# Block 0 of a hybrid decoder layer: ScalarE's C and D tables and key masks placed behind its copies for block 1, TensorE's third and fourth C tile placed earlier

### Which function is being tuned?

```python
def hybrid_layer(x, ...):
    h = rms_norm(x, g_pre_mix)
    q, k, v, g, gk_lr, u = jnp.split(h @ w_in, cuts, axis=-1)
    lg = log_sigmoid(gk_lr @ w_gk2 + b_gk) / 16.0          # key gate
    ...                                                    # GLA: 4 heads, chunked, causal:
    def step(S, xs):
        att = jnp.where(causal, jnp.einsum('bhtd,bhsd->bhts', q_i, k_i), 0.0)
        o = jnp.einsum('bhts,bhsv->bhtv', att, v_i) + jnp.einsum('bhtd,bhdv->bhtv', q_i, S)
        S = jnp.exp(bl_i[..., 0, :])[..., None] * S + jnp.einsum('bhsd,bhsv->bhdv', ke_i, v_i)
    ...                                                    # S5: 32 groups, 64 complex states each:
    bu = einsum('blgj,gnj->blgn', u, B_bar)
    h_s5 = associative_scan(combine, (a_bar, bu))
    y = Re(einsum('gjn,blgn->blgj', C, h_s5)) + d_skip * u
    y5 = rms_norm(gelu(y) * sigmoid(gelu(y) @ w_s5_glu))
    x = x + rms_norm(concat([o_gla, y5]) @ w_o, g_post_mix)
    h = rms_norm(x, g_pre_ffn)
    return x + rms_norm((silu(h @ w_gate) * (h @ w_up)) @ w_down, g_post_ffn)
```

### What does the change do?

On ScalarE, START2 (four `CAT` multiplications and eight `DG` multiplications) moves from 2 to 9.5 and the first two `kmask` groups of block 0 from 7 to 13.5. On TensorE, in block 0 alone, C tiles 2 and 3 move from 9 and 13 to 5 and 8.5. No operation is added, dropped or altered.

```diff
         def MIDS(b):                                  # TensorE
             for ft in range(4):
-                yield (3.5, 3.6, 9, 13)[ft]
+                yield (3.5, 3.6, 5, 8.5)[ft] if b.first else (3.5, 3.6, 9, 13)[ft]
                 bk = take("v", "C", b.idx, ft)
...
         def START2():                                 # ScalarE
-            yield 2
+            yield 9.5
             a.wait_ge(*T.at("CA"))
             a.wait_ge(*T.at("dlo"))
...
                         a.mul(kendm[q % 2][:, i, :], kendT[:, 0, :, :].rearrange("p r x -> p (r x)"),
                               col1[:, 4 * q + i:4 * q + i + 1]).then_inc(*T.up("act_mid", ("kendm", q)))
-                yield 7
+                yield 13.5
                 kmask(0)
                 kmask(1)
```

### What does the profiler show before the change?

One profiled execution on the slowest core, in us unless ns is written; L12 is line 12 of the kernel. 1 busy time (PEld: TensorE's weight loads), 2 busy tenths in 40 slices (PEclk: granted clock), 3 DMA queues, 4 the chain that ended last, 5 costly groups with the idle time before them and its releaser, 6 DMA issues.

```text
span 1026.3 us, 18673 instructions; the slowest of 8 cores (1009.4 to 1026.3 us)
## 1 busy us (share of the span) xinstructions
PE 870.2 (85%) x6752; PEld 490.0 (48%) x6752; DVE 523.1 (51%) x883; ACT 487.8 (48%) x855; POOL 79.4 (8%) x149
## 2 busy tenths in 40 slices
PE   0457678898787979874989899999999999999986
PEld 0334455565555656542534444444444444444464
DVE  6666878888887868888123213321232212311131
ACT  5783666767667666546345522541245212311131
POOL 3003111111111111100004000000000000000000
PEclk9975889898998989886889999999999999999999
DMA  8726974383736545196806913200231003100220
GB/s 268 242 61 93 169 158 104 78 169 64 160 90 124 115 87 126 35 245 222 292 36 118 207 51 109 97 1 1 82 126 39 1 1 124 62 1 1 82 83 22
DMA packets 43197, 106.41 MB, mean 104 GB/s; under 512 B 5057, under 2 KB 18514, under 8 KB 41954
## 3 DMA queue, kind: packets, MB, share of 16 engines
q1 hardware_dynamic: 28994, 85.28, 26.1%
q0 software_dynamic: 14112, 19.93, 14.9%
HBM read 102.42 MB, written 34.23 MB: 133 GB/s over the span
## 4 chain that ended last, share of the span: by engine, by line
PE 69%; DVE 10%; ACT 9%; issue 7%; DMA 4%; SPq 0%; ACTq 0%; DVEq 0%
PE bankA L885 14%; PE bankV L885 14%; PE pairW L938 8%; PE pairO L938 7%; PE bankA L626 6%; PE bankV L626 3%; PE pairO L872 3%; PE pairW L872 3%; DMA wst<-w_in 2%; PE bankA L639 2%; DMA x1r<-x_scratch 1%; DVE tp L1597 1%; PE pairW L842 1%; PE pairW L852 1%; DVE X L1601 1%
## 5 line engine op out<-in xcount | busy, mean ns | idle before, releaser
L1691 DVE TENSOR_TENSOR actT<-sgt,bankV 128x512 bf16<-128x512 f32 (+1 forms) x110 | 66.5, 607 | 216.6 <-PE bankV L885 173.4
L1266 ACT ACTIVATE sgt<-bankA 128x512 f32<-128x512 f32 (+1 forms) x110 | 57.5, 533 | 165.0 <-PE bankA L885 153.1
L885 PE MATMUL bankA<-h2T,wgA 128*128 128x512 bf16 (+1 forms) x440 | 91.5, 351 | 7.1 <-ACT sgt L1266 7.1
L626 PE MATMUL bankA<-hT,win 128*128 128x256 bf16 (+3 forms) x648 | 83.4, 291 | 12.6 <-ACT vb L1063 6.2
L885 PE MATMUL bankA<-h2T,wgB 128*128 128x512 bf16 (+1 forms) x440 | 89.9, 347 | 2.9 <-ACT sgt L1266 2.9
L885 PE MATMUL bankV<-h2T,wuA 128*128 128x512 bf16 (+1 forms) x440 | 91.1, 350 | 0.8 <-DVE actT L1691 0.8
L885 PE MATMUL bankV<-h2T,wuB 128*128 128x512 bf16 (+1 forms) x440 | 89.9, 347 | 0.0
L626 PEld LDWEIGHTS bankA<-hT,win 128*128 128x128 bf16 (+1 forms) x648 | 65.2, 107 | 25.6 <-issue 15.0
L885 PEld LDWEIGHTS bankA<-h2T,wgA 128*128 128x128 bf16 x440 | 39.7, 98 | 49.3 <-issue 10.0
L885 PEld LDWEIGHTS bankV<-h2T,wuA 128*128 128x128 bf16 x440 | 40.1, 99 | 43.7 <-issue 3.1
L885 PEld LDWEIGHTS bankV<-h2T,wuB 128*128 128x128 bf16 x440 | 39.8, 98 | 41.5
(11 more groups left out here) (299 smaller groups left out, 1478.1 us busy)
## 6 DMA issues: line engine op xcount, KB each, us to landing
x_scratch<-xf SPq DMA_DIRECT2D x17, 512.0 KB, 4.1
x1r<-x_scratch SPq DMA_DIRECT2D x17, 512.0 KB, 5.7
x1o<-x_scratch SPq DMA_DIRECT2D x17, 512.0 KB, 4.2
wst<-w_in SPq DMA_DIRECT2D x8, 1032.0 KB, 9.0
xt<-xp SPq DMA_DIRECT2D x16, 512.0 KB, 7.2
xf<-xp SPq DMA_DIRECT2D x16, 512.0 KB, 11.9
yp<-ot SPq DMA_DIRECT2D x16, 512.0 KB, 2.9
wg_bf<-w_gate POOLq DMA_DIRECT2D x32, 176.0 KB, 9.9
```

Source lines behind the costliest of these rows:

```text
L626: ins = mm(bk[0:M, o0:o0 + ntb], lhsT=win[:, kt, c0:c0 + M], rhs=hT[:, kt, 0:ntb], start=kt == 0, stop=kt == 7)
L885: ins = mm(bk[:, 0:ng], lhsT=wt[half][:, kt, c0:c0 + 128], rhs=h2T[:, kt, 0:ng], start=kt == 0, stop=kt == 7)
L1266: actv(sgt[ff % 2][:, 0:ng], bank("a", "gate", gi, ff)[:, 0:ng], AF.Silu).then_inc(*T.up("act_ffn", ("free", "gate", gi, ff), ("sgt", gi, ...
L1691: tt(actT[:, ff, 0:ng], sgt[ff % 2][:, 0:ng], bank("v", "up", gi, ff)[:, 0:ng], ALU.mult).then_inc(*T.up("dve_ffn", ("free", "up", gi, ff) ...
```

### How long did it take before?

| | before |
|---|---|
| time, median of 3 runs (range) | 1030.54 us (1028.82 to 1031.08) |
| profiled execution, its own time | 1027.88 us |
| its span on the slowest core (core 0) | 1026.3 us |
| spans of the eight cores | 1009.4 to 1026.3 us |
| TensorE matmul busy | 870.2 us (85%) |
| VectorE busy | 523.1 us (51%) |
| ScalarE busy | 487.8 us (48%) |
| GpSimd busy | 79.4 us (8%) |
| chain that ended last, by engine | TensorE 69%, VectorE 10%, ScalarE 9%, issue 7%, DMA 4% |

### What was expected?

The prediction took ScalarE's order to bound the kernel where the change acts: waits of 4.90 and most of 3.40 us go, together 8.3, less 0.8 for VectorE, gives 7.5 us gain. Predicted: 1023.0 us, between 1019.0 and 1027.5 us.

### Faster or slower?

| | before | after |
|---|---|---|
| time, median (range) | 1030.13 us (1028.82 to 1031.08, 4 runs) | 1020.24 us (1017.89 to 1023.53, 4 runs) |
| profiled execution, its own time | 1027.88 us | 1023.53 us |
| its span on the slowest core | 1026.3 us (core 0) | 1021.9 us (core 1) |
| spans of the eight cores | 1009.4 to 1026.3 us | 1003.5 to 1021.9 us |
| TensorE / VectorE / ScalarE busy | 870.2 / 523.1 / 487.8 us | 870.6 / 522.5 / 488.2 us |

What follows compares the result with a forecast made beforehand.

Steps and rivals of the forecast that it cites:

- ScalarE's order bounds the stage: Block 1's input: tables ahead of the key copy and masks cost TensorE 4.90 and 3.40 us, together 8.30 us to gain.
- The price of 0.8 us: Ahead of the gate projection: the fourth C tile, moved forward, waits for VectorE to free a bank, an estimated 0.8 us.
- a forecast of 7.5: TensorE's gate projection: starts near 70 us instead of 77.56, from 8.3 − 0.8 = 7.5 us.
- the one from the gate projection to the end: State product near 76.5 us instead of 84.35; later stages, bound by TensorE, start earlier by the same 7.5 us.
- the tables and masks fit on ScalarE: ScalarE behind the input copies: gate copy ends near 77 instead of 79.9 us, its reader doesn't wait; masks fill idle time.
- The way to a slower kernel: TensorE's stops like that of 5.29 us come twice more: 10.6 − 7.5 = 3.1 us slower, 1033.6 us; chance slower 0.04.

### Why was the prediction right, and where its terms were off?

The main cause of the measured gain is ScalarE's order. Before, it worked 6.5 us on the C and D tables ahead of the key copy, which frees a PSUM bank (one of the banks that TensorE's products land in), and 3.5 us on masks between its copies of block 1's input. All distances below count on each core from the first C product, TensorE's first matmul for the four C tiles that feed the S5 scan; the state product is the matmul that takes the copied keys. With the two moves on ScalarE and nothing else, the state product of block 0 came at 10.69 us, as with the full change, against 18.71 us before (medians of eight cores).

- **That ScalarE's order bounds the stage** held. The prediction named two waits of TensorE, 4.90 us ahead of the transposes and 3.40 us ahead of the gate projection; both vanished. Each followed its own part: with the tables alone moved the state product came 5.3 us sooner, with the masks alone 3.1 us. Their sum, 8.5 us, is slightly more than the 8.0 us that both gave together; VectorE's passes, the next limit, explain at most a part of that, as the gate projection, which did not wait for them in these runs, shows most of it already (5.3 and 3.1 us alone, 8.1 us together). The Trainium skill, in "PSUM — Partial Sum Buffer" under "Engine vs sequencer instructions", says that ScalarE's queue is strictly first in, first out. The trace before agrees: the last key transpose ended at 63.98 us, and ScalarE copied its result only at 71.06 us, when the tables issued ahead of it were done.
- **The price of 0.8 us** for the C tiles moved forward, an estimate for which no row was named, was a mis-sized term: they wait 0.76 and 0.65 us for VectorE, 1.4 us together. On the profiled cores the gate projection still came 11.74 − 4.21 = 7.53 us earlier, for a forecast of 7.5. That match is partly luck: a third wait for ScalarE, of 0.24 us, went too, and the sixteen transposes of block 1's input took 1.65 us instead of 2.35 (the first eight of them after ran in 0.62 us, in a stretch with a granted clock of 0.89; the eight behind the long wait before took 1.17 us at 0.50).
- **The step that failed** is the one from the gate projection to the end: the prediction let the state product follow the gate projection's gain, to "near 76.5" us instead of 84.35 (7.5 us would give 76.85). It named no limit behind ScalarE. With the full change the limit is VectorE, whose four passes over the C tiles take 7.73 us back to back. With ScalarE's moves alone four cores had the gate projection 0.6 to 0.8 us sooner than with the full change and the state product at the same 10.68 or 10.69 us; on the other four it still followed the gate projection, and came at 10.53 to 10.92 us. The two limits thus lie within some 0.2 us of each other. So TensorE's C tiles, which the prediction counted as part of the change at a price, contribute next to nothing beside the others; alone they save about 1.8 us. That the state product came 7.85 us sooner on the profiled cores, just as forecast, is luck: VectorE's limit happens to lie there.
- **That the tables and masks fit on ScalarE** held: the gate copy ended at 73.87 us (73.53 + 0.34), 10.6 us after the first C product (before 14.1), its reader did not wait for it, and 2.65 us of ScalarE's idle time remained behind the masks.
- **The size.** Forecast was a gain of 7.5 us; the stage became 8.1 us shorter (median of eight cores, up to block 0's output), and the time fell by 9.9 us, with an interval from 5.4 to 11.1 us. The 8.1 us lie ahead of the state product: from there to block 0's output it was 37.3 us before and after (medians). One core's rows give such a gain only roughly: the first wait, 4.90 us on the core that was read, was 4.64 to 6.33 us over the eight. Whether the remaining 1.8 us between 8.1 and 9.9 are real can't be told from these runs: the interval covers both, and the ratio of 0.992 makes the fall 8.2 us.
- **TensorE's clock** is a term that the prediction left out; what it adds is not shown. The key gate's second product, four fp32 matmuls behind the state product, took 2.07 us on four cores before and 1.12 to 1.13 us on the others, after 1.12 to 1.52 us on all. The four reached block 0's output at 56.6 to 57.6 us, the others at 54.6 to 55.5, and had the four longest spans of that execution. The time is that of the slowest core, so it may gain more than the median stage does, but one execution of each kernel can't show that. On core 0 before, where the product took 2.07 us, the granted clock in the stretch from 79 to 90 us was 0.50, the 1.2 GHz level; on core 1 it was 0.78, so part of that stretch ran at 2.4 GHz. The Trainium skill, in "TensorE: Matmul & The Clock Gate" under "What's actually happening", calls the throttled state the default and activity what releases it; the traces agree in so far as the clock stood at 0.50 from 70 to 78 us on both cores, around the 3.40 us wait. But these waits don't decide whether the product is slow: with TensorE's two C tiles moved alone both waits stayed, and it took 1.12 to 1.13 us on all eight cores, while with both waits gone by ScalarE's moves alone one core of eight still took 2.07 us. What does decide it stays open.
- **The way to a slower kernel**, more stops of TensorE with no visible releaser, did not come about: such stops in block 0's output took 5.7 us per core before and 5.2 us after (means of eight cores). On the slowest cores alone they did grow, from 6.35 to 8.44 us, which is 2.1 us where the prediction's rival needed 10.6.

### What carries over to other kernels?

Work that nothing reads soon belongs behind the copies that free PSUM banks, even on an engine that is busy only half the time: 10 us of tables and masks cost 8 us here because of where they stood. When several waits are removed together, look for the engine that comes next, VectorE here, and try each part alone: a part that helps by itself, like the 1.8 us of TensorE's C tiles, may be worth next to nothing beside the others. Where whole runs spread by over 10 us, the distance between two marks in the instruction stream, read on every core, still tells parts of 2 to 8 us apart: over the eight cores of one execution the one used here varied by 0.2 to 1.6 us.

### What did the runs show of the hardware that was not expected?

TensorE stops in block 0's output, without any releaser in the trace, at the same two places of its instruction stream wherever the stage lies in time: behind the 18th of 32 products of one group (on every core before and after) and behind the 10th of 32 of another (on all eight cores before, on six of eight after). Before, on core 0, timeline of TensorE (stops of 5.29 and 1.06 us, each given at the end of the line behind it):

```profile
131.13 0.41 PE L842 MATMUL pairW<-Hpb,CAT 128*32 128x32 bf16 x14 [5.29 <-issue]
...
137.50 0.36 PE L842 MATMUL pairW<-Hpb,CAT 128*32 128x32 bf16 x22 [1.06 <-issue]
```

After, on core 1, the same two places in the chain that ended last:

```profile
114.64 4.47 issue
...
124.80 3.97 issue
```

One stop lasts from about 1 to 5.3 us, and it differs by core and run. The change moved both about 9 us earlier on these two cores, counted from the first C product, and left them in the stream where they were. The DMA engines were busy then (a share of 0.97 from 125 to 138 us before, of 0.91 from 114 to 129 us after).

The kept traces point to a cause. All 30 stops of the two profiles end 1.1 to 1.7 us after a 16 KB packet of a DMA queue that the profile marks "instruction" has landed: in the lines above packets landed at 129.61 and 136.01 us before, and at 117.65 and 127.31 us after. On the two cores without the second stop the packet had landed 1.1 and 1.9 us before that group of products began. So TensorE seems to wait there for its next instructions to be loaded, and how long it waits goes by when that packet lands. No run changed the loading or the DMA traffic, so this stays a reading of the traces.
